# One conditioning instruction over two adjacent slots, and all low halves of the first stage on VectorE

**Trace summary.** How to read it: one execution, slowest core, us unless ns; L and a number is a source line. 1 busy time by engine, 2 the same in 40 slices (tenths; PEclk the granted TensorE clock), 3 DMA queues, 4 the chain that set the end, 5 groups by cost and what they waited for, 6 DMA issues and landing times.

```text
span 504.8 us, 5980 instructions; the slowest of 8 cores (497.0 to 504.8 us)
## 1 busy us (share of the span) xinstructions
PE 465.0 (92%) x2252; PEld 314.7 (62%) x2252; DVE 289.8 (57%) x473; ACT 158.4 (31%) x267; POOL 104.1 (21%) x52
## 2 busy tenths in 40 slices
PE   4665999999999899999989999999998999999994
PEld 1554878888887688555567647777644664566531
DVE  4899799996879266224032655765765443443202
ACT  4842425444352611221012222554441212022002
POOL 0054669777575710000000000000000000000000
PEclk9977989888898889998989999998899989999999
DMA  8999999989999948999999999988699999899794
GB/s 231 335 329 341 317 321 301 296 296 299 281 321 320 344 127 228 330 342 322 325 327 318 335 330 331 320 286 261 199 292 349 344 328 332 295 315 336 239 306 140
DMA packets 45879, 151.33 MB, mean 300 GB/s; under 512 B 5349, under 2 KB 6133, under 8 KB 45340
## 3 DMA queue, kind: packets, MB, share of 16 engines
q1 hardware_dynamic: 45628, 150.68, 92.0%
q10 hardware_dynamic: 192, 0.27, 0.2%
q0 software_dynamic: 32, 0.01, 0.0%
HBM read 150.39 MB, written 0.55 MB: 299 GB/s over the span
## 4 chain that ended last, share of the span: by engine, by line
PE 67%; DMA 15%; DVE 10%; issue 4%; ACT 3%; SPq 1%; DVEq 0%; ACTq 0%
DMA w_raw<-stream 13%; PE bank L645 8%; PE bank L782 8%; PE bank L646 8%; PE bank L647 8%; DVE w_raw L1272 6%; PE bank L690 4%; PE bank L693 4%; PE bank L803 4%; PE bank L696 3%; PE bank L751 3%; DMA x_sb<-x 2%; PE bank L864 2%; PE bank L866 2%; PE bank L865 2%
## 5 line engine op out<-in xcount | busy, mean ns | idle before, releaser
L1019 ACT ACTIVATE w_hi<-w_raw 128x512 fp32r<-128x512 f32 (+6 forms) x71 | 58.2, 826 | 119.4 <-DMA w_raw<-stream 93.3
L1546 POOL TENSOR_TENSOR w_lo<-w_raw,w_hi 128x896 fp32r<-128x896 f32 (+5 forms) x31 | 72.8, 2356 | 54.1 <-ACT w_hi L1019 54.0
L782 PE MATMUL bank<-w_raw,xo_mix 128*64 128x512 f32 (+2 forms) x288 | 72.5, 566 | 1.0 <-ACT staged L1139 1.0
L645 PE MATMUL bank<-w_hi,h_hi 128*128 128x512 f32 (+1 forms) x128 | 46.3, 362 | 3.4 <-DVE w_lo L1218 3.4
L690 PE MATMUL bank<-h_hi,w_hi 128*128 128x512 f32 x112 | 34.2, 453 | 12.3 <-ACT h_hi L1072 12.3
L646 PE MATMUL bank<-w_lo,h_hi 128*128 128x512 f32 (+1 forms) x128 | 44.0, 343 | 0.0
L647 PE MATMUL bank<-w_hi,h_lo 128*128 128x512 f32 (+1 forms) x128 | 43.9, 343 | 0.0
L1218 DVE TENSOR_TENSOR w_lo<-w_raw,w_hi 128x512 fp32r<-128x512 f32 (+2 forms) x40 | 35.5, 905 | 13.9 <-ACT w_hi L1019 13.7
L1272 DVE CUSTOM_DVE_ANT_0 w_raw<-w_raw,c_bc,half_g 128x1024 f32<-128x1024 f32 x16 | 21.5, 1342 | 35.6 <-DMA w_raw<-stream 35.3
L782 PEld LDWEIGHTS bank<-w_raw,xo_mix 128*64 128x64 f32 x288 | 22.1, 139 | 29.9 <-issue 26.4
L1272 DVE CUSTOM_DVE_ANT_0 w_raw<-w_raw,c_bc,b 128x1024 f32<-128x1024 f32 x16 | 31.7, 1983 | 11.0 <-DMA w_raw<-stream 11.0
(11 more groups left out here) (215 smaller groups left out, 745.2 us busy)
## 6 DMA issues: line engine op xcount, KB each, us to landing
w_raw<-stream SPq DMA_DIRECT2D x233, 512.0 KB, 9.4
w_raw<-stream SPq DMA_DIRECT2D x18, 448.0 KB, 7.8
w_raw<-stream SPq DMA_DIRECT2D x18, 256.0 KB, 11.3
x_sb<-x SPq DMA_DIRECT2D x4, 1024.0 KB, 11.0
w_raw<-stream SPq DMA_DIRECT2D x7, 320.0 KB, 4.6
w_raw<-stream SPq DMA_DIRECT2D x8, 274.0 KB, 9.7
w_raw<-stream SPq DMA_DIRECT2D x8, 262.0 KB, 8.3
w_raw<-stream SPq DMA_DIRECT2D x2, 384.0 KB, 8.0
```

Source lines behind the costliest of these rows:

```text
L645: pe.matmul(dst, a_hi, b_hi, start=first, stop=False)
L782: mm = pe.matmul(dst[rows, 0:n], xo_mix[:, k, 0:OWN], raw(w)[:, ws], start=k < 2, stop=k >= KT - 2)
L1019: act.activation(split(w)[0], raw(w), ACT.Copy).then_inc(hi_done, 1)
L1546: pool.tensor_tensor(lo, raw(w), hi.bitcast(F32), ALU.subtract).then_inc(pool_lo, 1)
```

**Old kernel.**

| | before |
|---|---|
| time, median of 3 runs (range) | 511.65 us (505.42 to 511.94) |
| profiled execution: its own time | 507.07 us |
| profiled execution: span | 504.8 us |
| TensorE busy | 465.0 us (92%) |
| VectorE busy | 289.8 us (57%) |
| ScalarE busy | 158.4 us (31%) |
| GpSimd busy | 104.1 us (21%) |
| mean stream rate | 300 GB/s |
| chain that ended last | PE 67%, DMA 15%, DVE 10% |

**Reference program.**

```
mod = silu(c) @ w_ada + b_ada                 # 2048 -> 3 * 2048
shift, scale, gate = split(mod, 3)
h = rms_norm(x, pre_norm) * (1 + scale) + shift
proj = h @ w_in                               # keys and values: for all 512 tokens
...
x = x + gate * rms_norm(y @ w_out, post_norm)
```

**Patch.** The two halves of a conditioning column block now come one after the other in the stream, and one VectorE instruction reduces both, 2048 elements, out of two slots (in the order 1, 0 where the pair wraps around from slot 11 to slot 0). It waits for both loads, and frees both slots. The two partial results half_sc and half_sh are gone. GpSimd makes no low halves any more; VectorE makes them after the conditioning of each step. The gate's conditioning units stay single.

```diff
     for k in range(KT):
-        units += [("ada", (n, half), HALF) for half in range(2) for n in (KT + k, k)]
+        for n in (KT + k, k):
+            wraps = len(units) % NRAW == NRAW - 1
+            units += [("ada", (n, half), HALF) for half in ((1, 0) if wraps else (0, 1))]
         units += [("first", (k,), FIRST_W)] + early(k)
...
         def lo_of(w):
-            return (pool_lo, POOL_W.index(w) + 1) if w in POOL_W else (lo_done, DVE_W.index(w) + 1)
+            return lo_done, S_OF[w] + 1
...
+            def ada_pair(a):
+
+                u, v = ADA[a], ADA[a + 1]
+                n = LOADS[u][1][0]
+                i = n % KT
...
+                dve.wait_ge(raw_in[u % NRAW], RAW_AT[u])
+                dve.wait_ge(raw_in[v % NRAW], RAW_AT[v])
+                low, high = sorted((u % NRAW, v % NRAW))
...
+                src = w_raw[:, low:high + 1:high - low, :]
+                dve.tensor_tensor_reduce(src, src, c_bc[:, :].rearrange("p (a n) -> p a n", a=2), scale, bias,
+                                         ALU.mult, ALU.add, end[:, i:i + 1]).then_inc(ada_used, 2)
...
             for k in range(KT):
                 if k == 2:
                     set_positions()
-                for q in range(ADA_PER):
-                    ada_unit(ADA_PER * k + q)
+                for q in range(ADA_PER // 2):
+                    ada_pair(ADA_PER * k + 2 * q)
...
-                    if q == FLUSH_AT and k >= 2:
+                    if q == 0 and k >= 2:
                         early_sums(k - 2)
+                for w in STEP_W[k]:
+                    lo_half(w)
+                dve.wait_ge(h_full, k + 1)
+                dve.tensor_tensor(h_lo[:, k, :], x_mix[:, k % 2, :], h_hi[:, k, :].bitcast(F32),
+                                  ALU.subtract).then_inc(h_ready, 1)
...
             early_sums(KT - 2)
+            for w in TAIL_W[:2]:
+                ada_before(WEIGHTS[w])
+                lo_half(w)
             dve.wait_ge(unit_used, FIRST_AT[-1] + 1)
...
             early_sums(KT - 1)
+            for w in TAIL_W[2:]:
+                ada_before(WEIGHTS[w])
+                lo_half(w)
             for n, e in enumerate(range(NE - N_TAIL, NE)):
-                ada_before(WEIGHTS[EARLY_AT[e]])
                 early_sum(e)
...
-            def lo_half(w):
-                hi, lo = split(w)
-                pool.wait_ge(hi_done, S_OF[w] + 1)
-                pool.tensor_tensor(lo, raw(w), hi.bitcast(F32), ALU.subtract).then_inc(pool_lo, 1)
-
-            for k in range(KT):
-                lo_half(STEP_W[k][0])
-                pool.wait_ge(h_full, k + 1)
-                pool.tensor_tensor(h_lo[:, k, :], x_mix[:, k % 2, :], h_hi[:, k, :].bitcast(F32),
-                                   ALU.subtract).then_inc(h_ready, 1)
-                for w in STEP_W[k][1:]:
-                    lo_half(w)
-            for w in TAIL_W:
-                lo_half(w)
```

More of the change, by code:

```diff
@@ L127 @@
 N_TAIL = sum(step == KT for step, _, _, _ in EARLY)
-FLUSH_AT = 1
 OWN_AFTER = 3 * (ADA_PER + 1) - 1
@@ L253 @@
 FK_AT = [[last_of("fk", lambda a, p=p, half=half: a[:2] == (p, half)) for half in range(2)] for p in range(PAIRS)]
-POOL_W = list(range(N_FIRST))
 def is_split(kind, where):
@@ L264 @@
 S_OF = {w: s for s, w in enumerate(SPLIT_W)}
-DVE_W = [w for w in SPLIT_W if w not in POOL_W]
 ISSUE = {w: [] for w in range(N_FIRST - 1, NW)}
@@ L476, in layer_program @@
              ("ks", [P, KVG, S], F32), ("kw", [P, KVG, S], F32)], o)
-        (c_tmp, half_sc, half_sh), _ = row([("c_tmp", [P, KT], F32), ("half_sc", [P, KT], F32), ("half_sh", [P, KT], F32)],
-                                           end_of["zs"] - 4 * KT * OWN)
+        c_tmp = at("c_tmp", [P, KT], F32, end_of["zs"] - 4 * KT * OWN)
         qf = at("qf", [P, HF, OWN], F32, end_of["vf_early"] - 4 * VF_EARLY * S)
@@ L534, in layer_program @@
             sem(n) for n in ("y_ready", "mix_read", "y_gained", "y_scale", "fin_done"))
-        pool_lo, h_ready, turned = (sem(n) for n in ("pool_lo", "h_ready", "turned"))
+        h_ready, turned = (sem(n) for n in ("h_ready", "turned"))
         block = ctx.enter_context(nc.Block())
         def lo_of(w):
-            return (pool_lo, POOL_W.index(w) + 1) if w in POOL_W else (lo_done, DVE_W.index(w) + 1)
+            return lo_done, S_OF[w] + 1
         def split(w):
@@ L1255, in _ @@
             dve.wait_ge(c_spread, 4)
+            def ada_pair(a):
+                u, v = ADA[a], ADA[a + 1]
+                n = LOADS[u][1][0]
+                i = n % KT
+                assert v == u + 1 and LOADS[v][1][0] == n < 2 * KT
+                if n < KT:
+                    scale, bias, end = 1.0, cols[:, R_ADA + i:R_ADA + i + 1], mod_sh
+                else:
+                    scale, bias, end = cols[:, R_PRE + i:R_PRE + i + 1], b1[:, i:i + 1], mod_sc
+                dve.wait_ge(raw_in[u % NRAW], RAW_AT[u])
+                dve.wait_ge(raw_in[v % NRAW], RAW_AT[v])
+                low, high = sorted((u % NRAW, v % NRAW))
+                assert LOADS[u if u % NRAW == low else v][1][1] == 0
+                src = w_raw[:, low:high + 1:high - low, :]
+                dve.tensor_tensor_reduce(src, src, c_bc[:, :].rearrange("p (a n) -> p a n", a=2), scale, bias,
+                                         ALU.mult, ALU.add, end[:, i:i + 1]).then_inc(ada_used, 2)
             def ada_unit(a):
@@ L1261, in ada_unit @@
                 i = n % KT
[L1262 to L1267, removed]
+                scale, bias, mid, end = cols[:, R_POST + i:R_POST + i + 1], b_gate[:, i:i + 1], half_g, g_cols
                 dve.wait_ge(raw_in[u % NRAW], RAW_AT[u])
                 if half:
-                    dve.wait_ge(ada_used, a if n >= 2 * KT else a - 1)
+                    dve.wait_ge(ada_used, a)
                 src = w_raw[:, u % NRAW, 0:HALF]
```

**Outcome.** Change in run time: -1.3%.

| | before | after |
|---|---|---|
| time, median (range) | 511.79 us (505.42 to 515.18), 4 runs | 502.31 us (498.53 to 511.55), 4 runs |
| ratio of like runs, 95% interval | 1 | 0.9867 [0.9832, 0.9903] |
| profiled execution: its own time, span | 507.07, 504.8 us | 499.1, 497.3 us |
| median span of the 8 cores | 502.65 us | 493.95 us |
| VectorE, GpSimd busy | 289.8, 104.1 us | 282.2, 0.8 us |

The change is 1.33% faster: 6.7 us on 505.42 us, the lowest time of before. The two medians lie further apart (0.981) because runs in which one die was granted a lower clock count in them (505.52 and 511.55 us of the kernel after); the ratio leaves such runs out.

The account below looks back on a forecast made before the run. The first stage was taken as bound by VectorE's chain in its first three steps, then by late data and TensorE, and the kernel behind it by the stream; 3 + 2 + 1 = 6 us off 511.65 us gave 506 us, range 498 to 515 us.

Parts of the forecast that it names:

- VectorE's total hardly moves: First stage: conditioning falls from 120 us to 80 us in 32 pairs, while VectorE takes on some 40 us of low halves.
- The first three steps: Start of the first stage, a chain of VectorE work: a gain of only 1 to 2 us.
- the late step: Step starting at 63.46 us, its data late: VectorE needs about 8 us instead of 11.2 us, a gain of 3 us.
- TensorE is the limit: After the step starting at 63.46 us: TensorE, busy without a gap between 120 and 140 us, takes over the 3 us gained.
- one more place: Load landing at 158.13 us: conditioning up to 165.87 us takes 5 us instead of 7.7, another 2 us or so gained.
- the head start: Behind the first stage, the stream bounds the kernel and keeps the time gained in the stage, adding nothing.
- the other side: First stage: TensorE waits 1 us for low halves in each of 16 steps, about 522 us; slower by over 2%: 0.07.

**Why the prediction held, and which of its steps did not.**

The prediction was 506 us, within 2%, from a gain of 6 us in the first stage; the time was 502.31 us, and the ratio of like runs is 0.9867, 6.7 us on 505.42 us. The main cause is that GpSimd makes no low halves beside VectorE any more. With that alone (single conditioning instructions as before, all low halves on VectorE) the kernel took 0.989 [0.9856, 0.9925] of before and the 64 conditioning instructions of the stage fell from 120.0 to 83.8 us. With the joining alone, GpSimd still making the low halves, it took 0.9959 [0.9939, 0.9978]. The move takes away two things at once: VectorE's conditioning gets shorter, and TensorE no longer waits for low halves made on GpSimd (1.3 to 3.5 us by core for weights, in the profile of the kernel before at a granted clock of 1.00). That GpSimd's running alone costs much is shown by the kernel in which it works for nobody; how the 1.1% divides between the two was not measured, and the prediction had only the first.

- *A conditioning instruction costs 1.3 us while GpSimd rests and up to 3.1 us beside it; a pair will cost about 2.5 us; VectorE's total hardly moves.* Right. Pairs took 2.38 us; the low halves that VectorE took over came to 42.9 us against some 40 us forecast; VectorE's busy time went from 289.8 to 282.2 us. With GpSimd kept busy on resting data, nobody in the stage waiting for it, the first pair of a step took 3.76 us and the kernel 1.0823 of before. The Trainium skill, "SBUF — State Buffer", section "Who interferes with whom", says that a VectorE instruction with two inputs in SBUF contends with a GpSimd instruction that reads SBUF, and that the later one is held back until the other is done. The trace agrees: an instruction of 3.12 us ended 1.09 us after the GpSimd instruction beside it, and without one it takes 1.27 to 1.35 us.
- *The first three steps gain 1 to 2 us, the late step another 3 us.* The first three steps gained 1.9 us (h_hi of the third at 46.7 us before and 44.8 us after; medians of 8 cores, means of two profiles each), but at the fifth step nothing of it was left (62.9 and 63.2 us), which the sum did not allow for. The late step then gained 2.1 us instead of 3, so that by the sixth step all gains together were 1.8 us (75.9 and 74.1 us). The second load of a pair came late as well: in the first six steps the pairs waited up to 2.1 us for it or its partner, and the stream already ran at 335 GB/s with a DMA share of 1.01. The joined instruction waits for both loads, and so can't start on its first half. That this is what ate the first gain was not tested by itself.
- *From then on TensorE is the limit, and only one more place, before the last step, gives 2 us.* This step failed. It was read off one core, where TensorE's granted clock was 0.86 to 0.88. Another core of the same profile, at 1.00, had VectorE busy 20.00 of 20 us between 80 and 100 us and TensorE 18.26. A second profile of the same kernel, at 1.00, shows the same on its slowest core, and conditioning as 37.1% of the chain between 60 and 168 us there. From the sixth to the last step the gain was 2.6 us: 1.7 us up to the one before the last, where none was forecast, and 0.9 us in the last, instead of 2.
- *Behind the stage the head start is kept.* It grew. 4.4 us at the last h_hi became 6.3 us at the first value panel and 7.5 us in the median span of the cores. The clock may be part of that: in the two profiles of the kernel before, TensorE's granted clock was 0.79 to 0.92 between 160 and 180 us, in a stretch where it had waited for the last rows of h; in the two after the change it was 0.91 to 1.00 there. How much of the further 3.1 us this makes was not measured by itself.
- *On the other side, low halves that queue on VectorE could hold TensorE up by 1 us in each step.* They did not: on none of the 8 cores did a first-stage matmul wait for a low half after the change, and on the slowest cores the waits for h stayed at 12.3 us.

So the sum came out near the measured gain by luck in part, with terms that missed in both directions: 4 us forecast up to the sixth step against 1.8 us, 2 us against 2.6 us from there to the last step, and none against 3.1 us behind the stage.

TensorE's clock as the whole explanation was tested and fell: on one chip and at equal clocks (0.97 to 0.98) the cores of the kernel before span 500.6 to 506.1 us, those of the changed one 494.2 to 500.7 us, with medians of 502.15 and 495.8 us.

**What to carry to other kernels.**

Work on GpSimd that reads SBUF is not free just because nobody waits for it: look at the spread of one instruction's time on VectorE (1.3 to 3.4 us here) and at what GpSimd does in the long ones, and price the move by the short time. Price as well what waits for GpSimd's own results. Before a stretch is called TensorE-bound, look at cores or runs where its granted clock is higher: the engine just behind it may be busy 20 of 20 us. A joined instruction waits for the last of its inputs, so look at how far apart they land before joining.

**What the runs showed of the hardware.**

- Joining two instructions of 1024 elements saved 0.24 us a pair (2.62 to 2.38 us), about one part in eleven. Beside a working GpSimd it saved more, 3.75 to 2.75 us.
- The slowing goes both ways. GpSimd's subtraction of 128 x 512 took 1.28 to 1.33 us where none of VectorE's conditioning ran beside it, and 1.96 us on average on the slowest core of the kernel before.
- VectorE's conditioning took the same time to within 0.6% once GpSimd rested (2.404 to 2.415 us over 16 instructions). The stream at 300 GB/s and more, and TensorE and ScalarE at work, did not touch it.
- The granted clock of the kernel before was 0.93 to 0.98 by core in one profile and 0.97 to 0.98 in another, at almost the same median span (502.65 and 502.15 us). Within the first, the cores of one die spanned 503.1 us at 0.937 and those of the other 501.4 us at 0.966 (medians): a clock lower by 3% went with 0.3% of time.
